# Scale and shift computed by quarters of the channels, first input blocks open together, input blocks between score and logit units

### What is the reference?

```python
c_act = jax.nn.silu(c)
mod = c_act @ w_ada[l] + b_ada[l]                      # w_ada: 1024 x 6144
shift_m, scale_m, gate_m, shift_f, scale_f, gate_f = jnp.split(mod, N_MOD, axis=-1)
h = rms_norm(x, norm_mix_w[l]) * (1.0 + scale_m[:, None, :]) + shift_m[:, None, :]
z = h @ w_in                                           # 256 x 1024 times 1024 x 5320
...
s = jnp.einsum('bqhd,bsd->bqhs', iq_b, ik)             # indexer scores, then the 64 best keys
score = jnp.einsum('bqh,bqhs->bqs', iw_b, jax.nn.relu(s))
...
logits = (jnp.einsum('bqhd,bqkd->bqhk', q_b, k_sel) * ATT_DH ** -0.5 + bias.transpose(0, 1, 3, 2))
p = jax.nn.softmax(logits, axis=-1)
```

### What was edited?

The eight tiles of shift and scale become column tiles: all eight rows a partition of 256 channels, scale and shift in turn. TensorE takes one or two of the eight rows of each with one-column products, VectorE the others; ScalarE, not VectorE, adds the bias and writes `hT`, one quarter of the channels at a time. The input blocks 0 to 2 have buffers of their own in memory that is used later only, are loaded between the ada tiles, and are accumulated in three banks by quarters. Block 3 is run in four parts behind the score units 1, 3, 5 and 7, block 7 in parts behind the logit units 1, 3 and 5 and after them, then block 8. The gate's product and half of its VectorE work move behind the attention's values.

```diff
@@ -65,17 +65,18 @@
     + [("GATE", 3272 + 256 * i, 256) for i in range(8)]
 )
 Z_AT = [0, 1, 2] + list(range(4, 22))
+FIRST_IN = 3
+FIRST_AFTER = {1: 0, 3: 1, 5: 2}
 Z_IQ, Z_IK, Z_KV, Z_QB, Z_F, Z_Q, Z_V, Z_G, Z_GATE = 0, 2, 3, 4, 6, 8, 10, 12, 14
 
 
 def mixer_stream():
 
-    tiles = []
-    tiles += [("ada", n) for n in range(8)]
-
-    ada_after = {2: 4, 5: 1, 6: 1, 7: 1, 8: 3, 11: 1, 13: 1, 16: 1, 17: 1, 18: 1, 19: 1}
-    ada = 8
-    for n in range(len(Z_BLOCKS)):
+    tiles = [("ada", n) for n in range(9)]
+
+    ada_after = {3: 1, 7: 2, 8: 2, 9: 2, 10: 2, 11: 1, 13: 1, 16: 1, 17: 1, 18: 1, 19: 1}
+    ada = 9
+    for n in range(FIRST_IN, len(Z_BLOCKS)):
         tiles.append(("in", n))
         for _ in range(ada_after.get(n, 0)):
             tiles.append(("ada", ada))
...
+        first_in = [level_x[:, :, :, :].rearrange("p a h t -> p (a h t)"), z[:, 14:18, :].rearrange("p a n -> p (a n)"),
+                    z[:, 10:14, :].rearrange("p a n -> p (a n)")]
...
 
+            if kind == "ada" and n < 8:
+                c0 = D * (1 - n % 2) + 256 * (n // 2)
+                return w_ada[0].rearrange("(p j) n -> p j n", j=KC)[:, :, c0:c0 + 256]
             if kind == "ada":
                 j0, c0 = 2 * (n % 4), D * (n // 4)
                 return w_ada[0].rearrange("(p j) n -> p j n", j=KC)[:, j0:j0 + 2, c0:c0 + D]
...
 
         def tile_at(kind, n):
 
+            a, w = tile_src(kind, n).shape[1:]
+            if kind == "in" and n < FIRST_IN:
+                return first_in[n].rearrange("p (a w) -> p a w", a=a), in_full[n], 48 if Z_BLOCKS[n][0] == "IKV" else 16
             s, full = place[(kind, n)]
-            a, w = tile_src(kind, n).shape[1:]
...
-        BROW_BANKS = (4, 5, 6, 7, 4, 5, 6, 7)
-        SHARED_ADA = (6, 7)
-        H_ORDER = (0, 2, 1, 3, 4, 6, 5, 7)
+        BROW_BANKS = (4, 5, 6, 7, 4, 4, 4, 4)
+        PE_ROWS = (2, 2, 1, 1, 1, 1, 2, 2)
 
         def z_bank(n):
 
-            return 6 if n == 0 else n % 2
+            return (6, 7, 4)[n] if n < FIRST_IN else n % 2
         Y_BANKS = (2, 3, 6, 7)
         T1_BANKS = (7, 4, 5, 7)
...
-                    if i in SHARED_ADA:
-                        sp.wait_ge(ada_rows, SHARED_ADA.index(i) + 1)
+                    if i < 8:
+                        sp.wait_ge(ada_rows, i + 1)
                 elif kind == "in":
                     sp.wait_ge(z_mm, i + 1)
                 elif kind == "out":
@@ -450,13 +458,18 @@
 
                     slot_read(*stream[n - RING])
                 dst, full, _ = tile_at(kind, i)
-                if kind == "in" and Z_BLOCKS[i][0] == "IKV":
+                sp.dma_start(dst, tile_src(kind, i)).then_inc(full, 16)
+                if n not in FIRST_AFTER:
+                    continue
+                i = FIRST_AFTER[n]
+                dst, full, _ = tile_at("in", i)
+                if Z_BLOCKS[i][0] == "IKV":
                     cols = w_in[0].rearrange("(k p) n -> p k n", p=P)
                     sp.dma_start(dst[:, :, 0:64], cols[:, :, 2560:2624]).then_inc(full, 16)
                     sp.dma_start(dst[:, :, 64:136], cols[:, :, 3200:3272]).then_inc(full, 16)
                     sp.dma_start(dst[:, :, 136:200], cols[:, :, 2624:2688]).then_inc(full, 16)
                 else:
-                    sp.dma_start(dst, tile_src(kind, i)).then_inc(full, 16)
+                    sp.dma_start(dst, tile_src("in", i)).then_inc(full, 16)
...
-            for hd in range(4):
-                brow_copy(hd)
+            brow_copy(0)
+            brow_copy(1)
             a.wait_ge(rs_ready, 1)
             for tt in range(TT):
                 nc.scalar.activation(h[:, tt, :], x_sb[:, tt, :], ACT.Copy,
                                      scale=small[:, 3 * TT + tt:3 * TT + tt + 1]).then_inc(h_ready, 1)
-            brow_copy(4)
-            brow_copy(5)
+            brow_copy(2)
+            brow_copy(3)
             a.wait_ge(rows_mm, 1)
             nc.scalar.activation(mix_col[:, 0:24], ps[:, 5, 0:24], ACT.Copy)
             nc.scalar.activation(ffn_col[:, 0:24], ps[:, 5, 32:56], ACT.Copy).then_inc(rows_ready, 1)
-            brow_copy(6)
-            brow_copy(7)
-            a.wait_ge(tr_mm, 2)
-            a.wait_ge(mod_ready, 2)
-            for k in (0, 1, 4, 5):
-                nc.scalar.activation(hT[:, k, :], ps[:, k // 2, T * (k % 2):T * (k % 2) + T], ACT.Identity,
-                                     scale=mix_col[:, 32 + k:33 + k], bias=mix_col[:, 24 + k:25 + k]).then_inc(hT_act, 1)
-
+
+            def first_columns(q):
+
+                for k in (2 * q, 2 * q + 1):
+                    a.wait_ge(col_mm, 2 * q + 1)
+                    a.wait_ge(pre_ready, 1)
+                    last = nc.scalar.activation(mix_col[:, 32 + k:33 + k], ps[:, 5, 64 + k:65 + k], ACT.Identity,
+                                                scale=mix_col[:, 16 + k:17 + k], bias=ffn_col[:, 32 + k:33 + k])
+                last.then_inc(col_used, 1)
+                for k in (2 * q, 2 * q + 1):
+                    a.wait_ge(col_mm, 2 * q + 2)
+                    last = nc.scalar.activation(mix_col[:, 24 + k:25 + k], ps[:, 5, 72 + k:73 + k], ACT.Identity,
+                                                bias=mix_col[:, k:k + 1])
+                last.then_inc(col_used, 1)
+                a.wait_ge(tr_mm, 2)
+                a.wait_ge(col_used, 2 * q + 2)
+                for k in (2 * q, 2 * q + 1):
+                    nc.scalar.activation(hT[:, k, :], ps[:, k // 2, T * (k % 2):T * (k % 2) + T], ACT.Identity,
+                                         scale=mix_col[:, 32 + k:33 + k], bias=mix_col[:, 24 + k:25 + k]).then_inc(hT_act, 1)
+
+            for q in range(4):
+                brow_copy(4 + q)
+                first_columns(q)
...
-            for n in range(3, 6):
+            for n in range(3, 7):
...
-            evac_z(6)
...
-                if s >= 2 and n == 0:
-
-                    v.wait_ge(ada_mm, s - 1)
+                if s >= 4 and n == 0:
+
+                    v.wait_ge(ada_mm, s - 3)
+                if s in (2, 3) and n == 0:
+                    v.wait_ge(col_mm, 8)
                 w, full, at = tile_at("ada", 4 * s + n)
                 v.wait_ge(full, at)
-                rows = 1 if 4 * s + n in SHARED_ADA else 2
+                rows = 2
...
+            def first_tile(n, lo=0, hi=KC):
+
+                dst = acc[:, n % 2, 256 * (n // 2):256 * (n // 2) + 256]
+                w, full, at = tile_at("ada", n)
+                v.wait_ge(full, at)
+                rows = KC - PE_ROWS[n]
+                for j in range(lo, min(hi, rows)):
+                    if j == 0:
+                        step(V.tensor_scalar(dst, w[:, 0, :], cc[:, 1, 0:1], None, ALU.mult))
+                        continue
+                    ins = V.scalar_tensor_tensor(out=dst, in0=w[:, j, :], scalar=cc[:, 1, j:j + 1], in1=dst,
+                                                 op0=ALU.mult, op1=ALU.add)
+                    if j < rows - 1:
+                        step(ins)
+                    else:
+                        after(ada_used, n + 1, ins)
...
-            ada_tile(0, 0)
+            first_tile(0, 0, 2)
             v.wait_ge(sq_done, 2)
             step(V.tensor_scalar(small[:, TT:2 * TT], small[:, 0:TT], 1.0 / D, EPS, ALU.mult, ALU.add))
             V.tensor_copy(small[:, 65:66], small[:, TT:TT + 1]).then_inc(ln_in, 1)
-            ada_tile(0, 1)
+            first_tile(0, 2, 4)
             v.wait_ge(ln_out, 1)
             newton_step(TT, TT, rs_ready)
-            ada_tile(0, 2)
-            ada_tile(0, 3)
-            ada_section(1)
-            mod_section(0)
-            mod_section(1)
-            v.wait_ge(tr_mm, 2)
-            for k in (2, 3, 6, 7):
-                V.tensor_scalar(hT[:, k, :], ps[:, k // 2, T * (k % 2):T * (k % 2) + T], mix_col[:, 32 + k:33 + k],
-                                mix_col[:, 24 + k:25 + k], ALU.mult, ALU.add).then_inc(hT_dve, 1)
-
+            first_tile(0, 4)
+            first_tile(1)
+            v.wait_ge(rows_ready, 1)
+            after(pre_ready, 1, V.scalar_tensor_tensor(out=ffn_col[:, 32:40], in0=mix_col[:, 8:16], scalar=1.0,
+                                                       in1=mix_col[:, 16:24], op0=ALU.add, op1=ALU.mult))
+            for n in range(2, 8):
+                first_tile(n)
...
-            ada_section(2)
+            ada_tile(2, 0)
+            ada_tile(2, 1)
...
-            mod_section(2)
...
-            ada_section(3)
+            ada_tile(2, 2)
+            ada_tile(2, 3)
+            ada_tile(3, 0)
+            ada_tile(3, 1)
...
+            mod_section(2)
+            ada_tile(3, 2)
+            ada_tile(3, 3)
...
-            def ada_columns(s):
-
-                if s == 1:
-                    pe.wait_ge(rows_ready, 1)
-                    for n in SHARED_ADA:
-                        w, full, at = tile_at("ada", n)
-                        j = 2 * (n % 4) + 1
-                        pe.wait_ge(full, at)
```

(210 more changed lines are left out.)

4 lines of the change are left out of this document (removed).

### Where does the old version spend its time?

One profiled execution on the slowest core, in us unless ns is written; L12 is line 12 of the kernel. 1 busy time (PEld: TensorE's weight loads), 2 busy tenths in 40 slices (PEclk: granted clock), 3 DMA queues, 4 the chain that ended last, 5 costly groups with the idle time before them and its releaser, 6 DMA issues.

```text
span 1243.0 us, 14293 instructions
## 1 busy us (share of the span) xinstructions
PE 1129.8 (91%) x5677; PEld 576.3 (46%) x5677; DVE 394.1 (32%) x832; ACT 197.1 (16%) x423; POOL 16.0 (1%) x29
## 2 busy tenths in 40 slices
PE   6999999999998898989898989898898989898987
PEld 5878899768433243434242433334242333242432
DVE  6486783534523030303030303122130303030325
ACT  3115423002111010102020201011010101020112
POOL 0120000000000000000000000000000000000000
PEclk9889999999999999999999999999999999999998
DMA  9995652757989999999999999999999999999994
GB/s 358 321 325 203 212 172 99 271 226 316 363 360 431 431 430 430 432 431 431 431 430 431 430 431 431 432 431 431 431 432 431 431 430 431 430 431 430 427 430 175
DMA packets 69047, 467.00 MB, mean 376 GB/s; under 512 B 8308, under 2 KB 33192, under 8 KB 43800
## 3 DMA queue, kind: packets, MB, share of 16 engines
q1 hardware_dynamic: 66368, 460.11, 89.5%
q0 software_dynamic: 1616, 6.23, 1.4%
q10 hardware_dynamic: 1032, 0.23, 0.1%
HBM read 463.93 MB, written 2.62 MB: 375 GB/s over the span
## 4 chain that ended last, share of the span: by engine, by line
PE 71%; DMA 26%; DVE 1%; issue 1%; SPq 1%; ACT 1%; DVEq 0%; ACTq 0%
DMA raw_ring<-in_w_mlp_dram 25%; PE ps L1877 20%; PE ps L1900 18%; PE ps L1604 7%; PE ps L1858 5%; PE ps L1593 4%; PE ps L1852 3%; PE ps L1910 3%; PE ps L1737 2%; PE ps L1748 2%; DMA raw_ring<-in_w_ada_dram 2%; PE ps L1691 1%; PE ps L1589 1%; PE ps L1528 1%; SPq L464 1%
## 5 line engine op out<-in xcount | busy, mean ns | idle before, releaser
L1877 PE MATMUL ps<-raw_b,xs 128*64 128x512 f32 x992 | 337.4, 613 | 59.1 <-DMA raw_ring<-in_w_mlp_dram 31.2
L1877 PE MATMUL ps<-raw_ring,xs 128*64 128x512 f32 x1040 | 355.2, 620 | 24.5 <-DMA raw_ring<-in_w_mlp_dram 23.6
L1877 PEld LDWEIGHTS ps<-raw_b,xs 128*64 128x64 f32 x992 | 109.2, 141 | 275.3 <-issue 233.1
L1384 DVE COPY hs_lin<-ps 128x512 f32<-128x512 f32 x16 | 11.1, 691 | 544.1 <-PE ps L1877 544.1
L1877 PEld LDWEIGHTS ps<-raw_ring,xs 128*64 128x64 f32 x1040 | 115.5, 142 | 109.4 <-issue 109.4
L1900 PE MATMUL ps<-raw_b,act 128*64 128x512 f32 x528 | 122.1, 602 | 3.4 <-DMA raw_b<-in_w_mlp_dram 2.7
L1900 PE MATMUL ps<-raw_ring,act 128*64 128x512 f32 x496 | 113.4, 595 | 0.0
L831 ACT ACTIVATE h<-ps 128x512 f32<-128x512 f32 x16 | 9.6, 597 | 486.4 <-PE ps L1877 486.4
L1604 PE MATMUL ps<-raw_ring,hT 128*128 128x256 f32 x384 | 84.5, 379 | 0.0
L1604 PEld LDWEIGHTS ps<-raw_ring,hT 128*128 128x128 f32 x384 | 72.3, 190 | 9.4
L1900 PEld LDWEIGHTS ps<-raw_b,act 128*64 128x64 f32 x528 | 38.4, 138 | 74.6 <-issue 74.6
(11 more groups left out here) (315 smaller groups left out, 854.3 us busy)
## 6 DMA issues: line engine op xcount, KB each, us to landing
raw_b<-in_w_mlp_dram SPq DMA_DIRECT2D x93, 2048.0 KB, 16.7
raw_ring<-in_w_mlp_dram SPq DMA_DIRECT2D x92, 2048.0 KB, 17.8
raw_ring<-in_w_ada_dram SPq DMA_DIRECT2D x24, 1024.0 KB, 9.6
raw_ring<-in_w_in_dram SPq DMA_DIRECT2D x20, 1024.0 KB, 7.4
raw_ring<-in_w_mlp_dram SPq DMA_DIRECT2D x8, 1024.0 KB, 8.4
raw_ring<-in_w_out_dram SPq DMA_DIRECT2D x4, 1024.0 KB, 9.0
raw_ring<-in_w_proj_a_dram SPq DMA_DIRECT2D x2, 1024.0 KB, 10.4
raw_ring<-in_w_proj_b_dram SPq DMA_DIRECT2D x2, 1024.0 KB, 10.5
```

Source lines behind the costliest of these rows:

```text
L1877: last = mm(ps[64 * ab:64 * ab + 64, nb, :], xs[:, 2 * i + j, SLOTS * ab:SLOTS * ab + SLOTS], expert_slot(slot_of(g, i, ab))[:, 2 * FF * j ...
```

### How long did it take before?

| | |
|---|---|
| median of three runs | 1245.85 us (1243.75 to 1246.67) |
| profiled execution | 1244.86 us, span 1243.0 us |
| TensorE busy | 1129.8 us, 91% of the span |
| VectorE busy | 394.1 us, 32% |
| ScalarE busy | 197.1 us, 16% |
| chain that ended last | TensorE 71%, DMA 26% |
| read from HBM | 463.93 MB, 375 GB/s over the span |

### What happened to the run time?

Slower: a run takes 1.1% more time than it did.

The changed kernel took 1259.95 us (median of four, 1258.45 to 1261.12) against 1246.26 us of the kernel before run beside it: 1.0109 times as long, 95% interval 1.0094 to 1.0125. The profiled execution took 1260.56 us, its span is 1258.7 us. TensorE is busy for 1135.8 us instead of 1129.8, VectorE for 398.8 instead of 394.1, ScalarE for 203.6 instead of 197.1. The span grew by 15.7 us, TensorE's busy time, in which products at half rate count double, by 6.0 only.

What follows compares the result with a forecast made beforehand. The prediction took TensorE to set the time where the change acts. Its terms, 6 (start) + 3.5 (interleaving) - 2.5 (wait for the exponentials), gave a gain of 7 us: 1239.0 us, range 1232 to 1245.5.

Steps and rivals of the forecast that it cites:

- the new start: Norm vectors to input blocks 0 to 2: TensorE sets the time, blocks end at 54.5 us, a gain of 6 us.
- the price at the high clock: At the start: 40 short products take 8.8 us and input blocks 21 us, ending near 54 us even at high clock.
- the way it would go wrong: At the start: short products with waits keep the clock low past 50 us, blocks end at 61, time 1248; slower 0.09.
- end its part near 37 us: At the start: VectorE's 52 short operations of about 0.49 us replace 14 long ones, ending some 8 us later.
- The gain of the interleaving: Score and logit units: blocks 3 and 7 and the moved gate product fill gaps and shorten low clock, gaining 3 to 4 us.
- The wait for the exponentials: Before the transposes of the probabilities: 8.6 us of blocks instead of 14.0 leave a new wait of 2 to 3 us.
- should find room: VectorE's two shifted tiles, 5.2 us, were expected to fit in without adding time.
- The expert stage moves as a whole: The expert stage behind was expected to shift as a whole, with no term of its own in the sum.

### Why was the prediction wrong?

The prediction was 1239 us, 7 us faster; the kernel took 1260, 14 us slower. It held that TensorE, not the loads or VectorE, would set the new start. That was right: with TensorE's 24 one-column row products left to VectorE, which then does 64 short operations for 52, the first three input blocks (0 to 2) ended at 60.4 us instead of 69.0.

**The main cause: the new start ends 8.4 us later instead of 6 earlier, because of the rows that TensorE now multiplies at the low clock.** All six traces with these rows on TensorE have the end of the three blocks at 66.1 to 69.1 us, both traces without them at 57.6 and 60.4, and the kernel before at 60.5. With the new start alone the kernel took 1257.2 us against 1246.1, which is the larger of the two halves of the loss. Taking the rows away brought the changed kernel from 1260.0 to 1255.0 us, and from 1255.0 to 1244.9 us when what VectorE had been given late was already back in its place.

The prediction put the end of the three blocks at 54.5 us: 40 short products at 0.22 us (8.8 us) and 21 us of blocks behind 21.5 us, with the late bias rows. Between 20.66 and 68.96 us the trace has 13.7 us of short products (9.1 of them the rows), 26.3 us of blocks, 4.0 us of bias rows and 4.3 us of pauses. The failed step is the price at the high clock: until some 44 us TensorE ran at the low one, the 1.2 GHz level, and the short products cost 4.9 us and the blocks 5.3 us more than the prediction's terms; the pauses it put at nothing. In the trace of one variant with the same start (the gate's vector put back, input block 9 and its load moved ahead) the granted clock, the third number from the end of a window's line, says so:

```profile
24.00:28.00 4.00, 4.00 (x12) 2.79 (x12) 2.96 (x8) 1.92 (x5) 0.00 (x0) 0.50 1.10 365
...
36.00:40.00 4.00, 4.00 (x11) 3.30 (x12) 1.66 (x4) 0.18 (x1) 0.00 (x0) 0.50 1.04 344
44.00:48.00 4.00, 4.00 (x23) 3.23 (x23) 1.63 (x10) 1.11 (x4) 0.00 (x0) 1.00 1.03 400
```

The engine is busy for all of these windows and does eleven or twelve instructions at the low level and 23 at the high one; the shapes differ a little, but eight instructions of 256 columns took 3.62 us at 29 us in the changed kernel and 1.83 us at 47 us. The Trainium skill, "TensorE: Matmul & The Clock Gate", section "What's actually happening", says that the clock is set by how busy the engine has been recently. By that rule, filling the pauses should have helped. With two more products in the pauses TensorE did not stop from 15.1 to 42.8 us, and eight 256-column instructions still took 3.6 to 3.8 us at 30 and at 37 us; the time stayed at 1259.6. Busy in the profile's sense was not enough here. In that run the rises came behind runs of wide products and the fall behind one-column ones and bias rows, but no run changed the width of the products alone: what kept the clock low stays open.

The prediction did name the way it would go wrong, a low clock until past 50 us with the three blocks ending at 61 us and a time of 1248. The low clock came, but it ended near 44 us, and the blocks still ended at 69.0: even there the work at the low clock was priced too low. It blamed the waits between the short products, and filling two of them did not take the low clock away. As time of their own these waits had no term: four of 0.77 us, in which TensorE waits for ScalarE to empty the bank ahead of a new group of rows, and a last one of 1.2 us. VectorE, forecast to end its part near 37 us, ended it at 43.4, 3.2 of them spent waiting for one tile; that did not count, as TensorE was later still.

**The gain of the interleaving** (input blocks between the score and logit units, the gate's product at a time of high clock) was forecast at 3 to 4 us and was larger: from the end of block 2 to the first transposes of the probabilities the changed kernel does in 50.9 us what cost 59.1 before, 8.1 us less. It nearly pays for the start.

**The wait for the exponentials** was forecast at 2 to 3 us. It was 4.3, and the transposes behind it ran at half rate (3.81 us for 16 instructions): 5.6 us to the end of the attention's values. The prediction's own terms, 8.6 us of blocks against 3 and 10 us, give 4.4 us; it rounded them down, and left out the clock behind a pause.

**VectorE's moved work "should find room".** This step failed too. The prediction put the 5.2 us of two ada tiles at nothing, without a reason. What counts is a race behind the attention's values: TensorE works through input blocks while VectorE prepares the operands of the first level product (the products on `level_x`). Before, TensorE had 30.3 us of work there (four blocks and the small products), and VectorE took 25.6 us, 5.0 of them waiting for ScalarE, from its last read of the values to its first level operands. After, TensorE has 25.2 us, as one block was moved ahead, and VectorE 28.5 us (135.6 to 164.1), with the gate's addition (1.4 us) and two tiles (5.2 us) at its head. TensorE waits 4.2 and 0.8 us and runs the next 5.8 us of products at half rate; over the stretch up to the first projection that is 8.1 us. With the gate's vector put back this wait was 0.9 us, and the median fell from 1260.0 to 1251.4 us, of nine executions that lie at 1249.5 to 1251.4 and at 1257.6 to 1259.1. That is more than the 4.9 us that leaving out TensorE's rows gave in the changed kernel. Both are medians of executions that lie in two groups, so that the start is the larger cause rests on the two halves, 1257.2 us with the new start alone and 1254.6 with everything but it, and is close.

**The expert stage moves as a whole:** it did, roughly. A lag of 14.0 us at the first projection became 15.7 in the spans of the traced executions, which lie 0.6 us above and 1.4 us below the medians, 13.7 apart. Where the 1.7 us behind the first projection arise is open.

Sum of the trace: +8.4 (start) - 8.1 (interleaving) + 5.6 (exponentials) + 8.1 (VectorE) = +14.0 us.

### What carries over to other kernels?

Before moving small pieces of work to TensorE, price them at the rate at which it runs at that point, not at its best: 16 instructions with one column of output took 1.77 us at the high clock (111 ns each), and 32 took 6.96 us at the low one (217 ns each), in the kernel before. The Trainium skill, "TensorE: Matmul & The Clock Gate", section "LDWEIGHTS (loading the stationary operand)", says that the time of loading the weights goes by their number of columns. The trace agrees in that one column of output cost as much as the 128 columns of a transpose, 8 instructions in 0.87 us.

When a block is moved ahead to fill one gap, look up which wait it was hiding. Here each input block could cover either the exponentials or VectorE's preparation of the level operands; moving block 9 as well turned 4.3 us of the one wait into 4.4 us of the other. And in a ring of buffers a block can be used earlier only if its load stands earlier too: left where it was, the load cost 13.1 us.

### What did the runs show of the hardware that was not expected?

- A granted clock of 1.00 in the early windows is not always the rate. In the changed kernel's trace the windows from 24 to 44 us say 1.00, and eight 256-column instructions take 3.62 us at 29 us, as they do where another trace of the same start says 0.50; at 47 us they take 1.83. Durations are the safer sign.
- The rate can stay halved for long behind a short pause, though the engine is busy. Behind the wait of some 4.3 us for the exponentials 48 small instructions took 5.94 us in one trace and 10.34 in another (the gate's vector put back), and the block behind them 7.07 and 9.55: in the second, TensorE worked from 128 to some 145 us without a stop, and the windows from 128 to 144 us give a granted clock of 0.50.
- Loading tiles of 256 columns between blocks of 256 columns, from 8 to 36 us, the DMA engines moved 346 GB/s in 12,449 packets; the kernel before moved 392 GB/s in 5,384. VectorE waited 3.2 us for one tile; whether for the slower loads or for its ring slot is open, and the wait was not on the path.
